# Masking by a second row product, one exponential a head and reordered chunks in the second scan

### What does this kernel compute?

```python
def ssd_chunked(xh, dt, A, Bm, Cm):
    ...
    a_cum = jnp.cumsum((dt * A).reshape(b, nc, CHUNK, SSD_GROUPS, SSD_HPG), axis=2)
    seg = a_cum[:, :, :, None] - a_cum[:, :, None, :]
    causal = jnp.tril(jnp.ones((CHUNK, CHUNK), dtype=bool))[None, None, :, :, None, None]
    Lmat = jnp.exp(jnp.where(causal, seg, -jnp.inf)).astype(dtype)
    cb = jnp.einsum('bclgn,bcsgn->bclsg', Cc, Bc)
    y_diag = jnp.einsum('bclsg,bclsgr,bcsgrp->bclgrp', cb, Lmat, xdt)
    decay_states = jnp.exp(a_cum[:, :, -1:] - a_cum).astype(dtype)
    states = jnp.einsum('bclgn,bclgr,bclgrp->bcgrpn', Bc, decay_states, xdt)
    chunk_decay = jnp.exp(a_cum[:, :, -1]).astype(dtype)

    def step(h, inp):
        s_c, d_c = inp
        return d_c[..., None, None] * h + s_c, h
    ...
    y_off = jnp.einsum('bclgn,bcgrpn,bclgr->bclgrp', Cc, prev, jnp.exp(a_cum).astype(dtype))
    return (y_diag + y_off).reshape(b, S, SSD_GROUPS, SSD_HPG, SSD_HEAD_DIM)
```

### What does the change do?

The running sums go into a tile of 72 rows: 16 rows of high parts, 16 of low parts (with empty rows behind each), and 8 rows that hold -1 over one chunk each; `pick` gets, in these 8 rows, the head's own sums by key. One product of 72 rows then gives sum of query less sum of key. A second one, of the identity with `later`, adds the mask. ScalarE takes one exponential of 512 columns from PSUM, and there are three row banks. The mask, `pick` and the rows are loaded in the projection stage by GpSimd's DMA queue, with VectorE's copies beside them. In the chunks the state products come ahead of the diagonals, and the skip term is written by ScalarE in 16 instructions at the head of the stage. The subtraction that makes `w_q_low` moves to the end of VectorE's work.

```diff
+                pool.dma_start(mask, dram["causal_t"]).then_inc(m.consts, 16)
+                pool.dma_start(m.d_skip[:, :], dram["d_skip_2"].broadcast_to([P, SH])).then_inc(m.consts, 16)
+                pool.wait_ge(rows_clear, 2)
+                for at in (0, LOW_AT):
+                    pool.dma_start(m.pick_raw[at:at + SH, :, :], dram["pick"]).then_inc(m.consts, 16)
+                pool.wait_ge(low_ready, 1)
+                pool.dma_start(m.cum_raw[LOW_AT:LOW_AT + SH, :], soft[:, 3, :]).then_inc(m.cum_in, 16)
+                for part, rows_of in enumerate((m.cum[0:SH, :].bitcast(F32), soft[:, 3, :])):
+                    for c in range(TT):
+                        pool.dma_start(m.pick_raw[PAIR_AT + part * TT + c:PAIR_AT + part * TT + c + 1, :, :],
+                                       rows_of[:, c * P:(c + 1) * P]).then_inc(m.cum_in, 16)
...
+                dve.memset(m.cum_raw[:, :], 0.0).then_inc(rows_clear, 1)
+                dve.memset(m.pick_raw[:, :, :], 0.0).then_inc(rows_clear, 1)
                 dve.wait_ge(loads, 96)
+            if n == CONSTS:
+                dve.wait_ge(m.consts, 64)
+                dve.tensor_scalar(m.later[:, :], mask, -1.0, float(2 ** 100), ALU.add, ALU.mult)
+                dve.tensor_copy(m.ident_r[:, :], t.ident[:, :])
+                at, own = slice(PAIR_AT, PAIR_AT + 2 * TT), t.ident[PAIR_AT:PAIR_AT + 2 * TT, :]
+                dve.scalar_tensor_tensor(m.cum_raw[at, :].rearrange("p (c s) -> p c s", c=TT),
+                                         own[:, PAIR_AT:PAIR_AT + TT].unsqueeze(2).broadcast_to([2 * TT, TT, P]), -1.0,
+                                         own[:, PAIR_AT + TT:PAIR_AT + 2 * TT].unsqueeze(2).broadcast_to([2 * TT, TT, P]),
+                                         ALU.mult, ALU.subtract)
+                link(dve.tensor_copy(m.pick[0:PAIR_AT, :, :], m.pick_raw[0:PAIR_AT, :, :]))
...
-                link(dve.tensor_tensor_scan(m.a_cum[:, :], keep[:, :], soft[:, 0, :], 0.0, ALU.mult, ALU.add))
+                dve.wait_ge(rows_clear, 2)
+                link(dve.tensor_tensor_scan(m.a_cum, keep[:, :], soft[:, 0, :], 0.0, ALU.mult, ALU.add))
+                link(dve.tensor_copy(m.cum[0:SH, :], m.a_cum))
+                dve.tensor_tensor(soft[:, 3, :], m.a_cum, m.cum[0:SH, :].bitcast(F32), ALU.subtract).then_inc(low_ready, 1)
...
+LOW_AT = 32
+PAIR_AT = 64
+CUM_ROWS = PAIR_AT + 2 * TT
+CUM_LOADS = 16 * (1 + 2 * TT)
...
+            pe.wait_ge(small_moved, 1)
+            pe.matmul(a_last.rearrange("p c r -> p (c r)"), ones, last_diag[:, :, :].rearrange("p c r -> p (c r)"),
                       start=True, stop=True).then_inc(last_done, 1)
-            pe.wait_ge(cum_ready, 1)
-            pe.wait_ge(pick_ready, 1)
+            pe.wait_ge(m.consts, 64)
+            pe.wait_ge(rows_ready, 1)
+            pe.wait_ge(pairs_ready, 1)
 
             for r in range(SH):
-                if r >= 2:
-                    pe.wait_ge(masked, r - 1)
-                row = row_bank[r % 2][:, :, :].rearrange("p c s -> p (c s)")
-                pe.matmul(row, pick[:, r, :], cum.high[:, :], start=True, stop=False)
-                pe.matmul(row, pick[:, r, :], cum.low[:, :], start=False, stop=True).then_inc(rows_done, 1)
+                if r >= ROWS:
+                    pe.wait_ge(exps, r - ROWS + 1)
+                row = row_bank[r % ROWS]
+                pe.matmul(row[:, :, :].rearrange("p c s -> p (c s)"), m.pick[:, r, :], m.cum[:, :], start=True, stop=False)
+                pe.matmul(row[:, :, :], m.ident_r[:, :], m.later[:, :].unsqueeze(1).broadcast_to([P, TT, P]), start=False,
+                          stop=True).then_inc(rows_done, 1)
                 if FIRST_TURN <= r < FIRST_TURN + XB + SG:
                     turn(pe, r - FIRST_TURN)
 
@@ -2898,52 +2928,38 @@
         def _(dve):
             chain = core.chain(dve, "dve_step")
             link = chain.link
+            dve.wait_ge(m.cum_in, CUM_LOADS)
+            dve.tensor_copy(m.cum[:, :], m.cum_raw[:, :]).then_inc(rows_ready, 1)
             link(dve.memset(ones, 1.0))
             for c in range(TT):
                 last = dve.tensor_scalar(last_diag[:, c, :], t.ident[0:SH, 0:SH], m.a_cum[:, (c + 1) * P - 1:(c + 1) * P], None,
                                          ALU.mult)
             last.then_inc(last_ready, 1)
-            link(dve.tensor_copy(cum.high[:, :], m.a_cum[:, :]))
-            dve.tensor_tensor(cum.low[:, :], m.a_cum[:, :], cum.high[:, :].bitcast(F32), ALU.subtract).then_inc(cum_ready, 1)
-            dve.wait_ge(consts, 48)
-            dve.tensor_scalar(later[:, :], mask, -1.0, float(2 ** 100), ALU.add, ALU.mult)
             dve.wait_ge(small_done, 1)
-            link(dve.tensor_copy(a_tok[:, :, :, :], small[:, :, :, :]))
-            dve.tensor_scalar(neg_a[:, :, :], a_tok[:, :, 1, :], -1.0, None, ALU.mult).then_inc(small_moved, 1)
+            dve.tensor_copy(a_tok[:, :, :, :].rearrange("p c k r -> p k c r"), small).then_inc(small_moved, 1)
             for g in range(SG):
                 dve.wait_ge(cb_done, g + 1)
-                last = dve.tensor_copy(m.cb[:, g, :, :], bank[g][:, :].rearrange("p (c s) -> p c s", c=TT))
+                last = dve.tensor_copy(m.cb[:, g, :, :], cb_bank[g][:, :].rearrange("p (c s) -> p c s", c=TT))
             link(last)
             dve.wait_ge(last_done, 1)
-            dve.tensor_tensor(to_end[:, :, :], a_last[:, :, :], a_tok[:, :, 1, :], ALU.subtract).then_inc(ends, 1)
-            dve.wait_ge(ends_exp, 1)
-
-            def by_head(ap):
-                return ap.rearrange("p c (r d) -> p c r d", d=SHD)
+            dve.wait_ge(small_moved, 1)
+            dve.tensor_tensor(to_end[:, :, :], a_last, a_tok[:, :, 1, :], ALU.subtract).then_inc(ends, 1)
 
             def scaled(b):
                 cols, heads = slice(b * P, (b + 1) * P), slice(2 * b, 2 * b + 2)
                 dve.wait_ge(moved_act, b + 1)
+                if b == 0:
+                    dve.wait_ge(ends_exp, 1)
                 link(dve.tensor_tensor(by_head(m.x_dt[:, :, cols]), by_head(m.x_tok[:, :, cols]),
                                        a_tok[:, :, 0, heads].unsqueeze(3).broadcast_to([P, TT, 2, SHD]), ALU.mult))
                 dve.tensor_tensor(by_head(m.x_end[:, :, cols]), by_head(m.x_dt[:, :, cols]),
                                   to_end[:, :, heads].unsqueeze(3).broadcast_to([P, TT, 2, SHD]), ALU.mult)
 
...
             for r in range(SH):
-                if r + 1 < SH:
-                    hide_later(r + 1)
+                dve.wait_ge(exps, r + 1)
+                dve.tensor_tensor(m.between[:, r, :, :], m.between[:, r, :, :], m.cb[:, r // HPG, :, :], ALU.mult)
                 if FIRST_TURN + 1 <= r < FIRST_TURN + 1 + XB:
                     scaled(r - FIRST_TURN - 1)
-                dve.wait_ge(exps, r + 1)
-                dve.tensor_tensor(m.between[:, r, :, :], m.between[:, r, :, :], m.cb[:, r // HPG, :, :], ALU.mult)
             dve.wait_ge(squared, 2 * TT)
             for part, (lo, hi) in enumerate(LATENT_PARTS):
                 link(dve.tensor_scalar(m.lat_ss[:, part, :], m.lat_ss[:, part, :], 1.0 / (hi - lo), EPS, ALU.mult, ALU.add))
...
         @block.scalar
         def _(act):
-            act.wait_ge(consts, 48)
-            act.activation(pick[:, :, :].rearrange("k r p -> k (r p)"), pick_in, ACT.Copy).then_inc(pick_ready, 1)
+            act.wait_ge(m.cum_in, CUM_LOADS)
+            act.activation(m.pick[PAIR_AT:CUM_ROWS, :, :], m.pick_raw[PAIR_AT:CUM_ROWS, :, :], ACT.Copy).then_inc(pairs_ready, 1)
             act.wait_ge(small_moved, 1)
             act.activation(m.e_cum[:, :, :], a_tok[:, :, 1, :], ACT.Exp)
-            act.wait_ge(ends, 1)
-            act.activation(m.e_last[:, :, :], a_last[:, :, :], ACT.Exp)
-            act.activation(to_end[:, :, :], to_end[:, :, :], ACT.Exp).then_inc(ends_exp, 1)
             for r in range(SH):
-                act.wait_ge(masked, r + 1)
-                for c in range(TT):
-                    last = act.activation(m.between[:, r, c, :], m.between[:, r, c, :], ACT.Exp, bias=neg_a[:, c, r:r + 1])
-                last.then_inc(exps, 1)
+                if r == SH - 1:
+                    act.wait_ge(squared, 2 * TT)
+                act.wait_ge(rows_done, r + 1)
+                act.activation(m.between[:, r, :, :], row_bank[r % ROWS][:, :, :], ACT.Exp).then_inc(exps, 1)
+                if r == 0:
+                    act.wait_ge(ends, 1)
+                    act.activation(m.e_last[:, :, :], a_last, ACT.Exp)
+                    act.activation(to_end[:, :, :], to_end[:, :, :], ACT.Exp).then_inc(ends_exp, 1)
                 if r < 2 * TT:
                     tile, part = r // 2, r % 2
                     lo, hi = LATENT_PARTS[part]
@@ -2980,13 +2997,13 @@
...
+            def states(c):
+                if c >= 1:
+                    pe.wait_ge(state_ready, c)
+                for g in range(SG):
```

(149 more changed lines are left out.)

28 lines of the change are left out of this document (1 added, 27 removed).

### Where does the old version spend its time?

The page is one execution under the profiler, slowest core; times in us unless marked ns, Lnnn a source line. Parts: engine busy times, 40 slices in busy tenths (PEclk is TensorE's granted clock), DMA queues, the critical chain, the costliest instruction groups (busy, mean ns, idle before and its releaser), DMA issues. The chain is left out here.

```text
span 2922.9 us, 32475 instructions
## 1 busy us (share of the span) xinstructions
PE 2610.8 (89%) x11428; PEld 1793.1 (61%) x11428; DVE 1855.3 (63%) x3798; ACT 1284.2 (44%) x2867; POOL 688.3 (24%) x646
## 2 busy tenths in 40 slices
PE   6998987979889777799999999699899798999998
PEld 6876783434444232355555555499687566788887
DVE  6787467776777677777777776554565765433323
ACT  3244235444444444465666655444335354232222
POOL 3210003334444444434444434100000020000000
PEclk9998999999999999999999999899898799999999
DMA  6853047999999999999999999656231102123232
GB/s 242 290 176 119 23 158 308 416 406 409 420 420 404 420 411 421 417 414 419 417 410 417 416 401 417 239 184 194 80 99 35 38 23 94 58 87 101 91 104 72
DMA packets 131731, 750.81 MB, mean 257 GB/s; under 512 B 17408, under 2 KB 17936, under 8 KB 65248
## 3 DMA queue, kind: packets, MB, share of 16 engines
q0 software_dynamic: 81824, 575.43, 48.6%
q1 hardware_dynamic: 49744, 173.30, 17.2%
HBM read 746.57 MB, written 2.10 MB: 256 GB/s over the span
## 5 line engine op out<-in xcount | busy, mean ns | idle before, releaser
L1848 PE MATMUL peer_y<-rows,diag 128*128 128x512 f32 x2048 | 995.8, 613 | 168.2 <-ACT diag L1828 158.7
L1802 DVE CUSTOM_DVE_ANT_0 rows<-rows,hidden 128x1024 f32<-128x1024 f32 x512 | 627.6, 1226 | 359.7 <-DMA rows<-in_peer_table,experts 355.9
L1789 POOL DMA_INDIRECT rows<-in_peer_table,experts x512 | 594.5, 1161 | 985.4 <-PE peer_y L1848 768.1
L1848 PEld LDWEIGHTS peer_y<-rows,diag 128*128 128x128 f32 x2048 | 364.3, 192 | 582.5 <-ACT diag L1828 289.1
L1825 ACT ACTIVATE hid<-hid 128x1 f32<-128x1 f32 x512 | 102.6, 200 | 537.0 <-DVE hid L1802 530.9
L2452 DVE TENSOR_TENSOR piece_w_low<-piece_raw,piece_w_high 128x1024 fp32r<-128x1024 f32 x132 | 161.1, 1223 | 102.7 <-ACT piece_w_high L2447 102.5
L1828 ACT ACTIVATE diag<-ident,hid 128x128 f32<-128x128 f32 x512 | 205.6, 401 | 16.7
L2447 ACT ACTIVATE piece_w_high<-piece_raw 128x1024 fp32r<-128x1024 f32 x132 | 138.5, 1051 | 108.1 <-PE out_bank L152 77.6
L1826 ACT ACTIVATE hid<-hid,gates 128x1 f32<-128x1 f32 x512 | 150.9, 295 | 16.7
L150 PE MATMUL peer_y<-peer_feat_high,early_w_high 128*128 128x256 f32 x352 | 144.0, 409 | 1.4 <-issue 1.4
L426 ACT ACTIVATE proj_w_high<-proj_raw 128x1024 fp32r<-128x1024 f32 (+2 forms) x57 | 57.7, 1013 | 193.8 <-PE proj_pair L152 104.9
(11 more groups left out here) (569 smaller groups left out, 5549.4 us busy)
## 6 DMA issues: line engine op xcount, KB each, us to landing
ada<-in_w_ada POOLq DMA_DIRECT2D x96, 384.0 KB, 5.3
piece_raw<-in_ffn_w_gate SPq DMA_DIRECT2D x44, 512.0 KB, 3.5
piece_raw<-in_ffn_w_up SPq DMA_DIRECT2D x44, 512.0 KB, 4.5
piece_raw<-in_ffn_w_down SPq DMA_DIRECT2D x44, 512.0 KB, 3.6
query_raw<-in_peer_w_query SPq DMA_DIRECT2D x32, 512.0 KB
early_raw<-in_ffn_w_gate SPq DMA_DIRECT2D x22, 512.0 KB
early_raw<-in_ffn_w_up SPq DMA_DIRECT2D x22, 512.0 KB
early_raw<-in_ffn_w_down SPq DMA_DIRECT2D x22, 512.0 KB
```

The costliest lines, as they stand in the source:

```text
L1789: pool.indirect_dma_start(self.rows[:, b, :], None, self.table, bass.IndirectOffsetOnAxis(ap=self.experts[:, unit % self.SETS, n % TOPK:n ...
L1802: dve.tensor_tensor_reduce(out=self.rows[:, b, 0:D], in0=self.rows[:, b, 0:D], in1=self.hidden[:, tile, :], scale=1.0, scalar=0.0, op0=ALU ...
L1848: last = pe.matmul(self.y[self.bank(tile)][:, c * BANK:(c + 1) * BANK], self.diag[:, b, :], self.rows[:, b, D + c * BANK:D + (c + 1) * BAN ...
```

### What were the times without the change?

| | us |
|---|---|
| time, median of 3 runs | 2923.97 |
| profiled execution, its own time | 2924.72 |
| its span in the trace | 2922.9 |
| end of the projection stage, first VectorE instruction of `ssd_prepare` | 2238.94 |
| last VectorE instruction of `ssd_prepare` ends | 2279.90 |
| first product of `ssd_chunks` | 2280.50 |
| last VectorE instruction of `ssd_chunks` ends | 2321.07 |
| ScalarE's wait for the constants at the head of `ssd_prepare` | 3.87 |
| VectorE's wait for the first state product in `ssd_chunks` | 11.21 |
| 32 diagonal products of a later chunk (from 2298.43) | 3.68 |
| one DMA issue of a row block by GpSimd (`ada`), mean | 0.54 |

### Faster or slower?

Run time went down by 0.64%.

The changed kernel takes 2905.72 us (median of 4 runs, 2900.56 to 2911.15) against 2923.93 us for the kernel before (4 runs). The ratio is 0.9936, with a 95% interval of 0.9917 to 0.9956. So the time fell by 18.2 us. Two executions timed with the experiments, one of the kernel before (3743 us) and one of the kernel with the old chunk stage (4391 us), ran at a mean granted clock of 0.65 and 0.59 and are left out of every median and ratio.

What follows compares the result with a forecast made beforehand. VectorE was taken to pace the preparation before the change, TensorE its loop at half clock after, and TensorE the projection. Gains of 5 + 7 + 7 - 1 = 18 us gave 2906 us, range 2896 to 2916.

Steps and rivals of the forecast that it cites:

- The loop, "26 us": Head loop of the preparation: 26 us taken, between TensorE's 29 at half clock and VectorE's 21 at full; 7 us gained.
- 33 us for the loop before: Head loop of the preparation in the kernel before: taken as 33 us, the start of the 7 us gain.
- ScalarE's relief: Preparation: one exponential of 512 columns replaces four of 128, so ScalarE falls from 28.5 us.
- The head of the preparation, "about 5 us": Start of the preparation: the loop starts earlier because constants no longer come there (ScalarE idled 3.87 us); about 5 us gained.
- The chunks, "7 us": Chunk stage: four skip products leave VectorE and state products go first; about 33 us against 40.6, 7 us gained.
- 25 us at full clock and 31 with a slow start: Chunk stage: TensorE's own work at the two clock cases, followed by a tail of VectorE.
- The projection ahead, "1 us" lost: Projection stage ahead of the preparation: 1 us charged for VectorE's extra copies; row loads should land before 2239.
- The strongest way to the other side: Projection: copies and small loads delay weight splits and first row products by over 30 us, giving about 2936 us; slower: 0.02.

### Why was the prediction right, and where single steps were off?

The forecast was 2906 us with a range of 2896 to 2916, by a sum of 18 us: 5 in the head of the preparation (ahead of its first product with the scores), 7 in its loop over the 16 heads, 7 in the chunks, less 1 in the projection. The kernel took 2905.7 us, 18.2 us less than before. In the traces the terms came out as 3.3, 9.0, 7.7 and no loss, together 20.0 us. The engines and the waits were named rightly in the main; that the total is met to 0.2 us is luck, since one term was too large and another too small, and since one interval of the ratio is worth nearly 6 us each way.

**The main cause.** The loop over the heads in the preparation was paced by VectorE, busy 19.73 of 20 us, and the change took the mask addition of every head off it. The loop fell from 31.7 to 22.7 us. With that addition alone put back on VectorE a head took 2.53 us again, as before, whether TensorE's clock was full or half; the loop took 29.6 us, the two stages 74.3 us against 62.1, and the whole kernel 2914.0 us. So 7.0 of the 9.0 us come back with the addition. The other large part of the gain, 7.7 us, lies in the chunks.

**The loop, "26 us".** This step missed one price. It took a value between TensorE at half clock (29 us) and VectorE at full clock (21 us). The 29 us rest on 2.19 us of TensorE for a head with its turn, read where the row products have 16 rows. With the new row products of 72 and 128 rows a head with its turn takes 1.71 us at half clock, as the kernel with four exponentials a head shows, where 6 us of the loop ran at half clock; that is less than VectorE's 1.93 us, and its loop took 23.2 us. So with the new products VectorE was the limit at either clock, and the loop took 22.7 us: about 21 us of VectorE's own work, as forecast, and 1.5 us of waits for ScalarE among its first heads. With the row products cut to 16 rows, the clock stayed at 0.50, a head with its turn took 2.19 us on TensorE and the loop 27.5 us; how much of that is the clock and how much the 16 rows is open. The forecast also gave 33 us for the loop before. It is 31.7 us from the first product with the scores and 33.7 from the first mask addition, so from 31.7 to 26 the term would have been 5.7 us and not 7.

**The exponentials.** The sum gave ScalarE's relief no term, but its text put the relief down to one exponential in the place of four. Four of 128 columns straight from PSUM left the loop at 23.2 us; with a bias of zeros added to each it took 25.4 us, so the bias was the dear part of what was compared. The rest of the old price of 0.29 us (0.25 with a bias from PSUM) goes with reading SBUF in place, and was not tried apart. The Trainium skill, page "ScalarE: Activation LUTs", section "What ACT_TABLE_LOAD costs", says that each pointer operand of one value per partition adds about 93 ns. The two runs agree: 0.25 us from one to the next with it and 0.16 us without.

**The head of the preparation, "about 5 us".** Between the traces of the kernel before and of the changed kernel it gave 3.3 us. The wait of 3.87 us for the constants is gone, but the first exponential then waited 1.90 us for TensorE, whose first row products come behind 2.97 us of score products, at a granted clock of about 0.6 in that stretch. In the kernel that differs only in the skip term of the chunks, the clock was full there: the score products took 2.05 us, the wait 0.23 us and the head 4.3 us, a gain of 5.0 us. So the term was right where the clock was full, and too large by 1.7 us where it fell; the sum had no term for that fall.

**The chunks, "7 us".** Right in size, 7.7 us, and in naming VectorE's wait of 11.2 us behind the first diagonal and the skip term. With the old order and the old skip term in the changed kernel the stage took 40.7 us against 33.4. With the new order and the skip term on VectorE it took 37.1 us. So the order is worth 3.6 us and the skip term 3.7 us in these traces. Set beside the kernel with four exponentials and a bias (34.6 us), in which the clock came back as late as in the kernel with the old skip term, the skip term is worth 2.5 us. The forecast priced TensorE at 25 us at full clock and 31 with a slow start, but gave 33 us for the stage without saying by which. The clock decides here: the same new stage took 38.0 and 38.2 us in the two traces in which half clock lasted through the first diagonal (6.93 us), so that only 2.5 to 2.7 us are left of the gain on the old stage. That the changed kernel had the clock back 3 us after its first state product was not worked out beforehand.

**The projection ahead, "1 us" lost.** No loss can be seen: that stretch took 145.5 us against 146.5 (146.8 in the kernel with four exponentials a head). GpSimd issued the nine row loads in 4.3 us, the last at 2219.4, 16 us before the stage that needs them began, and that stage's first copy from them did not wait for them. The strongest way to the other side, 30 us of delay by these loads, did not begin to happen.

The Trainium skill, page "TensorE: Matmul & The Clock Gate", section "What's actually happening", says that the clock follows how busy TensorE has been. Here a busy share of 91% at half clock (25.56 of 28 us, products of 16 rows between turns of 128) did not raise it, and neither did 90% in the kernel before (26.02 of 29 us). With 72 and 128 rows it was full or came back to full within the loop in all six traces, and it fell there after TensorE had been kept waiting (0.81, 1.50 and 1.30 us ahead of three turns with the mask on VectorE). So the falls agree with the page, and the two stretches over 16 rows show that the busy share of a row of the profile alone does not tell the clock.

### What carries over to other kernels?

Find the engine that paces a loop by adding up its operations per turn, and move whole passes off it, here a mask into a product of TensorE that accumulates in PSUM. Then ask what limits next, with prices for the new instructions: TensorE's price for a head was read off products of 16 rows (2.19 us) and was 1.71 us with the new ones at the same clock. In the two traces with products of 16 rows the clock also stayed low although they filled the time. In a stage that starts with a long product while the recurrence waits for a short one behind it, put the short one first. A single trace of a stage this short carries the clock of that execution: look at the granted clock before a few us are put down to an edit.

### What did the runs show of the hardware that was not expected?

- Two row products of 512 columns for each head over 72 and 128 rows brought the granted clock from 0.50 to 1.00 within 9 us of the start of the preparation; the same count and columns over 16 rows left it at 0.50 for all 28 us, at 91% busy. Rows and the values in them changed together, so which of the two counts is not separated.
- Four transposes of 128x128 between row products, all at half clock: the next product started 1.04 to 1.05 us after them where the row products have 16 rows (20 of 20 turns, in two kernels), and 0.70 to 0.77 us after them where they have 72 and 128 rows. What makes the difference was not tried.
- At the head of the chunks the clock was at half in every trace and came back after very different times. In the changed kernel it was full about 3 us after the start of the first state product, and 5.4 us after it in the kernel with the skip term on VectorE; with the old order it still was at half through all 7.06 us of the first diagonal; and with the mask on VectorE, or with 16 rows, the new order had half clock for the states and for the 6.93 us of the first diagonal as well. In the kernel with the mask on VectorE the clock had been at half for 17 us ahead of the stage, with 16 rows for the whole loop, and in the changed kernel for 4 us. What sets the cases apart was not tried.
- An exponential of 128 columns took its turn in 0.16 us from PSUM without a bias, in 0.25 us with one, and in 0.29 us in the kernel before, with a bias and in place in SBUF.
